# Expert passes: the next pass's up-projection in one piece, the gated rows turned behind it

## The edit

In the loop over passes, all eight tiles of the next pass's up-projection now stand ahead of the two turns of the gated rows. These turns are followed by the eight turns of the rows gathered for the pass after, and those by the wait for `hiddenT` and the down-projection. No operation is added or left out.

```diff
                 for p in range(PASSES):
                     b = p % 2
                     if p + 1 < PASSES:
-                        up(p + 1, range(KD // 2))
+                        up(p + 1, range(KD))
                     pe.wait_ge(s_hid[l], p + 1)
                     if p == 1:
                         pe.wait_ge(s_w8T, l + 1)
                     for c in range(2):
                         tr = pe.transpose(bank[6 + b][:, c * P:c * P + P], hidden[:, b, c * P:c * P + P], ident[:, :])
                     tr.then_inc(s_tr[l], 1)
-                    if p + 1 < PASSES:
-                        up(p + 1, range(KD // 2, KD))
                     if p + 2 < PASSES:
                         turn_h(p + 2)
                     pe.wait_ge(s_ht[l], p + 1)
```

## What the kernel has to compute

```python
def moe(h, router_w, router_b, w1, w3, w2):
    t = h.reshape(-1, d)                       # 384 tokens, d = 1024
    scores = jax.nn.sigmoid((t @ router_w).astype(jnp.float32))
    ...                                        # best group of 4 experts, then its top 2
    hid = jax.nn.silu(jnp.einsum('td,edf->tef', t, w1)) * jnp.einsum('td,edf->tef', t, w3)
    hid = hid * combine[:, :, None]            # combine: 0 for experts not chosen
    return jnp.einsum('tef,efd->td', hid, w2).reshape(bsz, s, d)
```

## Where the time went without the edit

| What | Value |
|---|---|
| time, median of 3 runs | 745.26 us (744.76 to 746.59) |
| span of the profiled execution | 746.4 us |
| TensorE matmul busy | 665.9 us (89%) |
| VectorE busy | 286.5 us (38%) |
| ScalarE busy | 158.9 us (21%) |
| 300 to 400 us (layer 0's passes): TensorE busy, DMA share | 96.05 us, 0.98 |
| 600 to 700 us (layer 1's passes): TensorE busy, DMA share | 95.82 us, 0.94 |
| longest idle of TensorE before an up-projection, layers 0 and 1 | 3.7 us, 4.2 us |

### Its profile

The page is one execution under the profiler, slowest core; times in us unless marked ns, Lnnn a source line. Parts: engine busy times, 40 slices in busy tenths (PEclk is TensorE's granted clock), DMA queues, the critical chain, the costliest instruction groups (busy, mean ns, idle before and its releaser), DMA issues.

```text
span 746.4 us, 11055 instructions
## 1 busy us (share of the span) xinstructions
PE 665.9 (89%) x4600; PEld 339.1 (45%) x4600; DVE 286.5 (38%) x635; ACT 158.9 (21%) x316; POOL 32.6 (4%) x88
## 2 busy tenths in 40 slices
PE   4699999999989867999977889999997499999784
PEld 2555555557755533333322544456654233333242
DVE  0504678366512374122100445920525721211027
ACT  2301000254421241111111430131013311111023
POOL 2000000000000001010001100000000111010030
PEclk9999999999999986999989999999999789999998
DMA  8996030769983377899996894543745788999852
GB/s 366 383 426 275 37 140 1 302 270 426 421 337 140 127 325 282 302 386 416 428 426 280 303 423 191 225 169 126 325 169 198 299 305 307 414 419 430 361 198 84
DMA packets 27555, 213.61 MB, mean 286 GB/s; under 512 B 2768, under 2 KB 6640, under 8 KB 15856
## 3 DMA queue, kind: packets, MB, share of 16 engines
q1 hardware_dynamic: 17568, 182.06, 60.2%
q0 software_dynamic: 4320, 15.73, 6.0%
q10 hardware_dynamic: 5616, 15.09, 5.1%
HBM read 199.62 MB, written 13.25 MB: 285 GB/s over the span
## 4 chain that ended last, share of the span: by engine, by line
PE 75%; DVE 12%; DMA 6%; issue 3%; ACT 2%; POOL 1%; SPq 0%; POOLq 0%; DVEq 0%; ACTq 0%
PE bank L1465 29%; PE bank L1709 18%; PE bank L1724 8%; PE bank L1804 4%; DVE work L855 3%; DMA ring<-in_ada_w 3%; PE bank L1518 2%; PE bank L1399 2%; DVE work L858 2%; DMA state<-y_slots,index 2%; PE bank L1611 2%; DVE xT L858 2%; DVE state L899 1%; PE bank L1690 1%; DMA y_slots<-work 1%
## 5 line engine op out<-in xcount | busy, mean ns | idle before, releaser
L1465 PE MATMUL bank<-state,ring 128*128 128x384 f32 x416 | 136.4, 487 | 1.2 <-ACT state L622 1.2
L1709 PE MATMUL bank<-ring,work 128*32 128x512 f32 x896 | 110.8, 639 | 7.9 <-issue 7.9
L1465 PEld LDWEIGHTS bank<-state,ring 128*128 128x128 f32 x416 | 78.2, 190 | 54.8 <-issue 2.3
L1465 PE MATMUL bank<-work,ring 128*128 128x384 f32 x256 | 83.4, 487 | 0.3 <-DVE work L855 0.3
L1465 PEld LDWEIGHTS bank<-work,ring 128*128 128x128 f32 x256 | 48.3, 190 | 34.9 <-DVE work L855 1.3
L1709 PEld LDWEIGHTS bank<-ring,work 128*32 128x32 f32 x896 | 29.2, 116 | 74.3 <-issue 74.2
L1256 DVE COPY work<-bank 128x512 f32<-128x512 f32 x18 | 12.4, 690 | 111.3 <-PE bank L1694 111.3
L1724 PE MATMUL bank<-ring,work 128*32 128x512 f32 x448 | 50.9, 595 | 2.6 <-ACT work L742 2.6
L858 DVE SCALAR_TENSOR_TENSOR work<-ring,csil,work 128x768 f32<-128x768 f32 x56 | 52.5, 1010 | 0.0
L858 DVE SCALAR_TENSOR_TENSOR xT<-bank,mod,xT 128x128 f32<-128x128 f32 x64 | 22.5, 411 | 68.2 <-PE bank L1465 67.0
L1804 PE MATMUL bank<-ring,state 128*128 128x512 f32 x96 | 41.9, 594 | 2.4 <-ACT state L622 2.4
(11 more groups left out here) (213 smaller groups left out, 716.8 us busy)
## 6 DMA issues: line engine op xcount, KB each, us to landing
ring<-in_moe SPq DMA_DIRECT2D x24, 2048.0 KB, 10.2
ring<-in_ada_w SPq DMA_DIRECT2D x12, 3072.0 KB, 15.1
ring<-in_moe SPq DMA_DIRECT2D x24, 1024.0 KB, 18.0
work<-in_ada_w SPq DMA_DIRECT2D x3, 3072.0 KB, 10.2
work<-in_moe SPq DMA_DIRECT2D x4, 2048.0 KB, 11.9
state<-in_moe SPq DMA_DIRECT2D x4, 2048.0 KB, 14.2
y_slots<-work ACTq DMA_DIRECT2D x16, 512.0 KB, 10.1
ring<-in_gm_in SPq DMA_DIRECT2D x4, 2048.0 KB, 7.6
```

What stands on the lines that cost most here:

```text
L1465: mm = pe.matmul(ps[:, 0:T], w[:, k, j * P:j * P + P], x[:, k, :], start=(k == 0), stop=(k == KD - 1))
L1709: mm = pe.matmul(bank[p % 2][rows, :], h_slotT[:, p % 2, k * P + BLOCK * n:k * P + BLOCK * n + BLOCK], held(place_of(e))[:, k * 512:k * 51 ...
```

## Measured

New time over old: 1.004, so close to no change.

| Kernel | Median of runs | Span of the profiled execution |
|---|---|---|
| before | 747.63 us (741.34 to 749.64, 22 runs) | 746.4 us |
| after | 749.72 us (745.31 to 753.08, 22 runs) | 745.5 us |

The ratio after to before is 1.004 with a 95% interval of 1.0023 to 1.0057: 1.7 to 4.3 us slower, 3.0 in the middle; the two medians by themselves lie 2.1 us apart. With 22 runs the kernel before stands 2.4 us higher than with the three known ahead of the prediction. The profiled execution of after took 747.52 us, 2.2 us under its median, and its passes of layer 0 began 2.5 us earlier (first up-projection at 283.91 us instead of 286.38), behind code that the change leaves as it was. So the two spans don't show the loss; the stages are compared instead.

What follows compares the result with a forecast made beforehand. TensorE sets the pace of a pass, weight loads by DMA its end. 1.1 us lost behind the wait against 0.6 us from earlier loads and perhaps 0.5 us of slow clock sum to about zero: 745.2 us, range 743.2 to 747.4.

Steps and rivals of the forecast that it cites:

- what stands behind the wait: Last pass of each layer, no gathered rows left: down-projection 0.57 us later per layer, 1.1 us in both.
- the bare copy: Last pass: down-projection directly follows the two turns, exposing ScalarE's 0.38 us copy; 0.57 us later per layer, switching included.
- earlier loads: Early in the loop, DMA not full: loads released about 0.5 us earlier, perhaps 0.3 us gained per layer, 0.6 in all.
- The saving is swallowed: Seven passes, each about 0.24 us shorter, 3.4 us over both layers: mostly only lengthens the wait before the last up-projection.
- Slow clock spent in the wait: Before the last up-projection: the longer wait uses up perhaps 0.5 us of the half-speed clock.
- way to end slower: Last up-projection of both layers wholly at half clock after longer idle: 2 to 3.5 us each, about 750 us; slower: 0.14.

## Review

### Why the prediction was wrong

**What set the time.** The forecast was 745.2 us, no change; measured were 749.72 us. Of the 4.5 us between, 2.4 are the kernel before, which stood at 745.26 us with three runs and at 747.63 with 22. The rest is the change: 2.1 us between the medians, 3.0 us (1.7 to 4.3) by the ratio. Within the uncertainty the loss comes from the pass of the last up-projection. With this up-projection alone in one piece the kernel took 1.0036 of the time before (1.0009 to 1.0063); with all the others in one piece and this one split, 1.0002 (0.9985 to 1.002). In that pass no gathered rows are left to turn, so nothing stands between the turns of the gated rows and the down-projection that needs them copied, and the copy of 0.38 us on ScalarE lies bare: TensorE idles 0.47 us. Measured at full clock, with seven unused matmuls filling the wait in both kernels, the down-projection starts 0.51 us later (7.91 instead of 7.40 us behind the start of the up-projection).

**The step that failed.** The prediction priced what stands behind the wait at 1.1 us, the bare copy alone, and set 0.5 us of slow clock and 0.6 us of earlier loads against it. Its path ended at the down-projection; the last store and the gather behind it, which it never named, it put at nothing. In layer 1 the stretch from the start of the last up-projection to that gather became 2.5 us longer, and only 0.5 us of this is the copy. The half microsecond of slow clock wasn't found. The rest of the 2.5 us, by the traces, is a longer last store in two executions of three and the slow clock, which ended later in these executions.

**The saving is swallowed: right for the time, but at the last wait of layer 1 only in part.** The prediction said that passes shorter by 0.24 us would only lengthen the wait for weights, apart from 0.3 us per layer from loads released earlier, while the DMA isn't full. A full pass did fall from 11.97 to 11.68 us, about 2 us over seven passes. The waits for weights rose from one of 3.7 to 4.2 us per layer to two, about 1 us and 4 us; at the last the DMA engines were full (share 1.02). But early in the loop they were not, as the prediction had it (in layer 1 before, share 0.76 at 600 to 610 us and 1.02 at 640 to 650), and in layer 1 the last up-projection started 97.4 to 98.0 us behind the first in the four traces with shorter passes, and 98.6 to 99.2 in three with passes as before (none with matmuls added ahead of the passes): 1.2 us sooner in the mean, four times the forecast. In layer 0 it was 97.8 to 100.5 against 99.1 to 99.6, nothing clear. In the time this can't be seen: all the shorter passes together moved it by 0.02% (0.15% less to 0.2% more).

**Slow clock spent in the wait: wrong.** The prediction took 0.5 us off because a longer wait would use up some of the slow clock. The lengthening went to a new wait one pass earlier, and the last wait stayed near 4 us, so the up-projection behind it met the same half clock: granted 0.50 in the 5 us from its start in both layers of the profiled kernel after, before TensorE was back at full. With the last up-projection whole, this clock cost it 1.7 to 2.9 us over its 7.1 us at full clock; split, the half ahead of the turns lost 1.7 to 2.7 us over its 3.6. The Trainium skill (TensorE: Matmul & The Clock Gate, Part 1) gives 1.2 GHz for an idle and 2.4 GHz for a busy array, and the trace agrees: 0.50 and 1.00. The prediction's way to end slower, about 750 us with the clock at half through the whole last up-projection, came near the measured time by luck: its wait wasn't longer (3.99 and 4.00 us after, 3.74 and 4.18 before), and in layer 1 the clock was back at 1.00 at 699 us, 4 us before this up-projection ended.

**The bare copy: right size, but it counts in one layer only.** The 0.57 us foreseen per layer measured 0.51 at full clock. In layer 0 it reached nothing: from the start of the last up-projection to the first gather of the results there were 21.85 us before, 21.85 after, 21.85 in a second run of after, and 21.07 with only that up-projection in one piece. From the issue of the store ahead of this gather to the gather it took 5.8 to 7.8 us there, with a load of 3 MB on the same DMA engines; that this load is what swallows the half microsecond wasn't tried.

**Layer 1: a stage that the prediction didn't look at.** No load runs there at the end, and the same stretch takes 16.94 us before and 17.57 us with the last up-projection alone split; with it in one piece 20.70 us, 18.62 in a second run, and 20.03 when nothing else is changed. On average that is 2.5 us more. Half a microsecond is the bare copy; 0.6 us is where the slow clock happened to end (it cost the last up-projection 2.3 to 2.8 us in these three executions and 1.7 and 2.3 in the two others); 1.4 us is the store. In two of the three executions 1.9 to 2.2 us more stand between the issue of the last store and the gather: 5.3 and 5.6 us instead of 3.4. A 16 KB fetch of instructions started within the 1.6 us behind the store's first packet; all but nine and three of the store's 144 packets were done after 1.6 us, and these came one by one from the moment at which the fetch ended. That fits one of the 16 DMA engines held up by the fetch; the trace doesn't name a packet's engine. The gather waits for the last of them. As the shorter passes bring the last up-projection 1.2 us sooner, less than the 2.5 us is left in the end: from the first up-projection of layer 1 to the gather the changed kernel took 118.24 us, and 116.58 in a second run, against 115.55 before, 1.9 us more in the mean, near the lower end of the measured loss. The Trainium skill (DMA: Bandwidth & Descriptors, on why a DMA increments its semaphore by 16) says that the engines of one transfer finish independently and that only the full count means all has landed; the trace is in line with it: 135 packets were through after 1.5 us, yet the gather came at 713.90 us, behind a last packet that ended at 712.67.

**What stays open.** The fetch met this store in two of the three traces of kernels with the last up-projection whole and no matmuls added, and in none of the seven others. The third of them shows that it isn't bound to happen, and its execution (749.64 us) was no faster than the median. How often the two meet over many runs, and why the fetch comes later when the up-projection isn't split, wasn't settled. With unused matmuls added to both kernels the fetch kept clear of the store, and before and after lay 0.2 us (0.0003) apart with seven in the wait and 0.9 us (0.0012) with 14 ahead of layer 1's passes; with uncertainties of 2 and 2.6 us that only fits, and the seven took the slow clock of layer 1 away as well. So the place of the loss is shown, the 0.5 us of the copy is shown, and the meeting is shown as an event of 2 us but not as the rest of the mean loss.

### What to carry to other kernels

Where an order hides a copy behind other work, look at the first and last turns of the loop by themselves: the cover that is there in seven passes may be missing in the eighth, and that one may stand behind the wait that swallows the savings of all the others. Time saved ahead of a wait for DMA is worth only what it brings the transfers forward (here 1.2 of some 2 us in layer 1, and nothing clear in layer 0); time added behind it counts in full, unless a later stage swallows it, as in layer 0. Read the stage behind the change to the point where both kernels meet again, not only up to the next matmul.

### What the runs showed of the hardware

A fetch of instructions shows in the traces as one DMA packet of 16 KB. It took about 1 us alone and 1.6 us in the trace in which it ran beside the bulk of a store; in the two traces in which it fell upon a store of 512 KB, that store took 1.9 to 2.2 us longer. The Trainium skill (Runtime: NRT & Kernel Launch, Instruction fetch mechanics) tells of blocks of 16 KiB and calls the cost of crossing from one to the next mostly hidden. The size agrees with the trace's packet (0.02 MB). In these two traces there was a cost of another kind, not to the engine that fetched but to the store beside it, on the path to the end.
